# A diffusion-trunk layer on one core: modulation moved from GpSimd to ScalarE, after the turn, and its weights streamed through a ring shared with W_qkv

### Which function is being tuned?

```python
mod = silu_c @ ada_w[i] + ada_b[i]          # (1, 1024) @ (1024, 6144)
mod_c = silu_cc @ ada_w[i] + ada_b[i]
sh1, sc1, g1, sh2, sc2, g2 = jnp.split(mod[:, None, :], 6, axis=-1)
csh1, csc1, cg1, csh2, csc2, cg2 = jnp.split(mod_c, 6)
u = x * (1 + sc1) + sh1                     # x: 2048 x 1024, 16 tiles of 128 tokens
uc = h * (1 + csc1) + csh1                  # ctx: 256 x 1024, 2 tiles
...
z = t @ w_qkv                               # w_qkv: 1024 x 1536, for u and for uc
q = (apply_rope(q, cos, sin) * scale)       # latent tokens only
k = apply_rope(k, cos, sin)
kc = the k columns of uc @ w_qkv            # no rotation for context tokens
```

### What was edited?

The separate `modulation` stage is gone; its work is done in `projection`. Ten 1 MB pieces (eight of ada_w, now 256 columns each, and two of W_qkv) and then four more of W_qkv are loaded by one queue into a ring of six homes, whose memory is later used by tiles of the pipeline. The modulation stays on chip: TensorE sums it into two rows, turns these rows, and VectorE keeps them as `mod_t` with features on partitions. ScalarE modulates the turned tile in eight activations of 128 x 128 with scale and bias per partition, into `u_all`, and `u_hi` and `u_lo` are made from that. GpSimd no longer modulates. The pieces of W_qkv are split between the first steps of the pipeline. The zero padding of the key and value scratch is stored by ScalarE's queue at step 18 of the pipeline, before the last tile's heads are split, in place of at the start; cos and sin are loaded by SyncE's queue behind the weights.

```diff
-def modulation(nc, d, io, scratch, const, wqkv_hi, wqkv_lo):
...
@@ -181,6 +97,24 @@
     NB = 2
     NBLK = d.QKV // BANK
     MC = 4 * d.D // d.NT
+    EC = BANK // 2
+    NA, NW = 2 * d.D // EC, d.QKV // EC
+    EB, ES = 4, 6
+    W_ORDER = (4, 5, 0, 1, 2, 3)
+    SEQ = [("a", 0), ("a", 1), ("a", 2), ("w", 0), ("a", 3), ("a", 4), ("a", 5), ("w", 1), ("a", 6), ("a", 7)]
+    SEQ += [("w", m) for m in range(2, NW)]
+    AT = {piece: i for i, piece in enumerate(SEQ)}
+    HOME = list(range(ES)) + list(range(ES - 1)) + list(range(len(SEQ) - 2 * ES + 1))
...
+        pair = sb("u_and_x", [P, 2, d.D])
+        u_all = pair[:, 0, :].rearrange("p (k n) -> p k n", k=d.KD)
+        x_in = [sb("x_in0", [P, d.D])[:], pair[:, 1, :]]
         u_hi = [sb(f"u_hi{b}", [P, d.KD, P], F32R) for b in range(2)]
         u_lo = [sb(f"u_lo{b}", [P, d.KD, P], F32R) for b in range(2)]
...
+        early = sb("first_ring", [P, EB, d.KD * EC])
+        ring = [early[:, b, :].rearrange("p (k n) -> p k n", k=d.KD) for b in range(EB)]
+        more = sb("first_more", [P, d.KD, EC])
+        ring += [more[:], pair[:].rearrange("p a n -> p (a n)").rearrange("p (k n) -> p k n", k=d.KD)]
+        ada_raw = ring[0]
+        q_split = early[:, 1, :].bitcast(F32R).rearrange("p (h a n) -> p h a n", a=2, n=d.DH)
+        qt_out = early[:, 2, :].rearrange("p (h n) -> p h n", n=P)
+        rot_b = early[:, 3, 0:ROT].rearrange("p (h n) -> p h n", n=d.DH)
+        v_split = early[:, 3, ROT:ROT + 2 * d.G * d.DH].bitcast(F32R).rearrange("p (g a n) -> p g a n", a=2, n=d.DH)
+        late = sb("late", [P, 2 * d.D])
+        mod = late[0:2, :]
+        k_split = late[:, 0:d.D].bitcast(F32R).rearrange("p (g a b n) -> p g a b n", a=2, b=2, n=d.DH)
+        kt_out = late[:, d.D:2 * d.D].rearrange("p (g a n) -> p g a n", a=2, n=P)
+        c_in = sb("c_in", [P, 2, d.KD])
+        mod_t = sb("mod_t", [P, 2, d.KD, 2])
+        zero = sb("zero", [P, P])
...
+        def first_cols(n):
+            at = (1 - n // (NA // 2)) * d.D + n % (NA // 2) * EC
+            return slice(at, at + EC)
...
+            sp.dma_start(c_in[:, 0, :], io["c"][0].rearrange("(p k) -> p k", k=d.KD)).then_inc(c_loaded, 16)
+            sp.dma_start(c_in[:, 1, :], io["c_ctx"].rearrange("(p k) -> p k", k=d.KD)).then_inc(c_loaded, 16)
+            sp.dma_start(mod, io["ada_b"][0:1, 0:2 * d.D].broadcast_to([2, 2 * d.D])).then_inc(bias_loaded, 16)
+            for i, (kind, n) in enumerate(SEQ):
+                if i >= ES:
+                    earlier, m = SEQ[i - 1 - HOME[:i][::-1].index(HOME[i])]
+                    sp.wait_ge(first_summed if earlier == "a" else w_lo_done, m + 1)
+                cols = first_cols(n) if kind == "a" else slice(W_ORDER[n] * EC, (W_ORDER[n] + 1) * EC)
+                sp.dma_start(ring[HOME[i]], (ada if kind == "a" else wq)[:, :, cols]).then_inc(early_loaded[HOME[i]], 16)
+                if (kind, n) == ("a", 0):
+                    load(0, 0)
+                if (kind, n) == ("a", 7):
+                    sp.wait_ge(first_summed, SEQ[ES - 1][1] + 1)
+                    load(1, 1)
+                if (kind, n) == ("w", 2):
+                    load(2, 0)
+            for table in ("cos", "sin"):
+                sp.dma_start(const[table][:], io[table].rearrange("(t p) h -> p t h", p=P)).then_inc(tables_loaded, 16)
...
+                if isinstance(n, int) and n == 0:
+                    sp.wait_ge(w_lo_done, NW)
                 wait(sp, ada_added, d.KD * n)
...
-            pool.wait_ge(rows_ready, 1)
-            def modulate(s, b):
-                r = 0 if is_latent(s) else 2
-                pool.wait_ge(x_loaded[b], 16 * ((s - b) // 2 + 1) if isinstance(s, int) else
-                             16 * (S0 // 2 + 1) + 8 * (s - S0 - b))
-                pool.tensor_tensor(x_in[b][:], x_in[b][:], rows[:, r, :], ALU.mult).then_inc(scaled, 1)
-                pool.wait_ge(scaled, s + 1)
-                pool.tensor_tensor(x_in[b][:], x_in[b][:], rows[:, r + 1, :], ALU.add).then_inc(modulated, 1)
-            modulate(0, 0)
...
+            act.wait_ge(c_loaded, 32)
+            act.activation(c_act[:], c_in[:], ACT.Silu).then_inc(c_ready, 1)
+            def convert_hi(m):
+                i, cols = AT["w", m], slice(W_ORDER[m] * EC, (W_ORDER[m] + 1) * EC)
+                act.wait_ge(early_loaded[HOME[i]], landed(i))
+                act.activation(wqkv_hi[:, :, cols], ring[HOME[i]], ACT.Copy).then_inc(w_hi_done, 1)
+            def store_pads():
+                act.wait_ge(zeroed, 1)
+                for t in (0, d.NT + 1):
+                    act.dma_start(scratch["kt"][:, :, :, t * P:(t + 1) * P].rearrange("p g s n -> p (g s) n"),
+                                  copies(zero[:], 1, 2 * d.G)).then_inc(pads_stored, 16)
+                    act.dma_start(scratch["v"][t], copies(zero[:], 1, d.G)).then_inc(pads_stored, 16)
...
                     act.wait_ge(x_turned, s + 1)
+                    if isinstance(s, int) and s == 0:
+                        act.wait_ge(mod_done, 2)
+                    wait(act, u_lo_done, s)
+                    st = 0 if is_latent(s) else 1
+                    for k in range(d.KD):
+                        last = act.activation(u_all[:, k, :], ps_x[:, k, :], ACT.Identity, scale=mod_t[:, 0, k, st:st + 1],
+                                              bias=mod_t[:, 1, k, st:st + 1])
+                    last.then_inc(u_done, 1)
+                    act.wait_ge(u_done, s + 1)
+                    apart(act, const["carried"])
                     wait(act, projected, blocks_before(s - 1))
-                    act.activation(u_hi[b][:], ps_x[:], ACT.Copy).then_inc(u_hi_done, 1)
+                    act.activation(u_hi[b][:], u_all, ACT.Copy).then_inc(u_hi_done, 1)
+                    if isinstance(s, int) and s <= 1:
+                        convert_hi(s + 2)
...
+                if isinstance(s, int) and s == 1:
+                    convert_hi(4)
+                    convert_hi(5)
+                if isinstance(s, int) and s == S1:
+                    store_pads()
+            convert_hi(0)
+            convert_hi(1)
...
-            dve.wait_ge(rows_loaded, 64)
-            dve.tensor_scalar(rows[:, 0:4:2, :], rows[:, 0:4:2, :], 1.0, None, ALU.add).then_inc(rows_ready, 1)
+            dve.memset(zero[:], 0.0).then_inc(zeroed, 1)
+            def convert_lo(m):
+                i, cols = AT["w", m], slice(W_ORDER[m] * EC, (W_ORDER[m] + 1) * EC)
+                dve.wait_ge(w_hi_done, m + 1)
+                dve.tensor_tensor(wqkv_lo[:, :, cols], ring[HOME[i]], wqkv_hi[:, :, cols].bitcast(F32),
+                                  ALU.subtract).then_inc(w_lo_done, 1)
+            dve.wait_ge(bias_loaded, 16)
+            for n in range(NA):
+                cols = first_cols(n)
+                dve.wait_ge(first_summed, n + 1)
+                dve.tensor_tensor(mod[:, cols], ps_q[0:2, n % 2 * BANK:n % 2 * BANK + EC], mod[:, cols],
+                                  ALU.add).then_inc(first_ready, 1)
+                if n == 2:
+                    convert_lo(0)
+                if n == 5:
+                    convert_lo(1)
+            for part in range(2):
+                dve.wait_ge(first_turned, 4 * (part + 1))
+                dve.tensor_scalar(mod_t[:, part], ps_t[part][:, 0, 0:2 * d.KD].rearrange("p (k s) -> p k s", s=2),
+                                  1.0 - part, None, ALU.add).then_inc(mod_done, 1)
...
-                        dve.tensor_tensor(u_lo[b][:], ps_x[:], u_hi[b][:].bitcast(F32), ALU.subtract).then_inc(u_lo_done, 1)
+                        dve.tensor_tensor(u_lo[b][:], u_all, u_hi[b][:].bitcast(F32), ALU.subtract).then_inc(u_lo_done, 1)
+                        if isinstance(s, int) and s == 0:
+                            convert_lo(2)
...
+                if isinstance(s, int) and s == 1:
+                    for m in range(3, NW):
+                        convert_lo(m)
...
+            def turn_first(n):
+                pe.wait_ge(first_ready, n + 1)
+                for h in range(2):
+                    k = 2 * (n % (NA // 2)) + h
+                    cols = slice(first_cols(n).start + h * P, first_cols(n).start + (h + 1) * P)
+                    last = pe.transpose(ps_t[n // (NA // 2)][:, 0, 2 * k:2 * k + 2], mod[:, cols], const["ident"][0:2, 0:2])
+                last.then_inc(first_turned, 1)
+            def sum_first(n):
+                i = AT["a", n]
+                pe.wait_ge(early_loaded[HOME[i]], landed(i))
+                wait(pe, first_ready, n - 1)
+                for k in range(d.KD):
+                    last = pe.matmul(ps_q[0:2, n % 2 * BANK:n % 2 * BANK + EC], c_act[:, :, k], ring[HOME[i]][:, k, :],
+                                     start=(k == 0), stop=(k == d.KD - 1))
+                last.then_inc(first_summed, 1)
             def turn_x(s, b):
-                pe.wait_ge(modulated, s + 1)
-                wait(pe, u_lo_done, s)
```

(59 more changed lines are left out.)

### What did one profiled run look like?

The page is one execution under the profiler, slowest core; times in us unless marked ns, Lnnn a source line. Parts: engine busy times, 40 slices in busy tenths (PEclk is TensorE's granted clock), DMA queues, the critical chain, the costliest instruction groups (busy, mean ns, idle before and its releaser), DMA issues.

```text
span 3642.8 us, 48743 instructions
## 1 busy us (share of the span) xinstructions
PE 3433.2 (94%) x17312; PEld 2755.1 (76%) x17312; DVE 2050.1 (56%) x2364; ACT 1499.9 (41%) x1836; POOL 867.1 (24%) x652
## 2 busy tenths in 40 slices
PE   4999779999999957999999999999999999999997
PEld 1888657777777736888888888888888888888885
DVE  2556466666666645555555555555555555555666
ACT  1222255555555512443343443443343433433442
POOL 2343124555555630000000000000000000000556
PEclk8999889999999978999999999999999999999999
DMA  7354532333333334566566566566566566566774
GB/s 244 121 177 150 189 106 84 100 94 96 98 100 93 96 118 139 185 207 208 182 208 199 176 209 202 184 207 207 185 207 197 180 209 198 184 207 203 248 271 144
DMA packets 340680, 620.61 MB, mean 170 GB/s; under 512 B 18276, under 2 KB 104324, under 8 KB 338564
## 3 DMA queue, kind: packets, MB, share of 16 engines
q1 hardware_dynamic: 313640, 569.69, 46.0%
q0 software_dynamic: 10080, 36.97, 4.4%
q10 hardware_dynamic: 16896, 13.11, 1.2%
HBM read 545.64 MB, written 74.09 MB: 170 GB/s over the span
## 4 chain that ended last, share of the span: by engine, by line
PE 57%; DVE 2%; POOL 1%; ACT 1%; issue 1%; DMA 0%; POOLq 0%; DVEq 0%; ACTq 0%
PE ps_a L1750 27%; PE ps_b L1750 27%; PE ps_et L1691 2%; DVE w_lo L1118 1%; POOL rstd L1447 0%; ACT w_hi L1115 0%; PE ps_i L1681 0%; DVE stats L1578 0%; DMA xg<-tok_scr,index 0%; POOL tile L1453 0%; DMA spare<-res_scr,index_near 0%; POOL tile L1451 0%; POOL spare L1451 0%; POOL spare L1453 0%; DVE y L1601 0%
## 5 line engine op out<-in xcount | busy, mean ns | idle before, releaser
L1118 DVE TENSOR_TENSOR w_lo<-raw,w_hi 128x2048 fp32r<-128x2048 f32 x384 | 896.7, 2335 | 971.1 <-ACT w_hi L1115 971.1
L1115 ACT ACTIVATE w_hi<-raw 128x2048 fp32r<-128x2048 f32 x384 | 735.6, 1916 | 1275.3 <-PE ps_a L1750 676.6
L1519 POOL DMA_INDIRECT res_scr<-y,index_out x30 | 67.0, 2233 | 1604.3 <-DVE y L1572 1484.8
L1750 PE MATMUL ps_b<-w_hi,xt_hi 128*128 128x512 f32 x1024 | 402.7, 393 | 0.0
L1750 PE MATMUL ps_a<-w_hi,xt_hi 128*128 128x512 f32 x1024 | 400.2, 391 | 0.0
L1750 PE MATMUL ps_b<-w_hi,xt_lo 128*128 128x512 f32 x1024 | 399.4, 390 | 0.0
L1750 PE MATMUL ps_b<-w_lo,xt_hi 128*128 128x512 f32 x1024 | 399.2, 390 | 0.0
L1750 PE MATMUL ps_a<-w_hi,xt_lo 128*128 128x512 f32 x1024 | 398.9, 390 | 0.0
L1750 PE MATMUL ps_a<-w_lo,xt_hi 128*128 128x512 f32 x1024 | 398.4, 389 | 0.0
L886 DVE TENSOR_TENSOR pt_lo<-ps_pt,pt_hi 128x512 fp32r<-128x512 f32 x320 | 219.2, 689 | 154.1 <-ACT pt_hi L788 152.1
L740 POOL TENSOR_SCALAR prob<-prob,inv 128x641 f32<-128x641 f32 x256 | 201.2, 808 | 345.4 <-DVE inv L879 345.4
(11 more groups left out here) (237 smaller groups left out, 6396.1 us busy)
## 6 DMA issues: line engine op xcount, KB each, us to landing
raw<-in_moe_w SPq DMA_DIRECT2D x192, 2048.0 KB, 7.9
k_in<-kt_scr SPq DMA_DIRECT2D x64, 384.0 KB, 4.2
ada_raw<-in_ada_w SPq DMA_DIRECT2D x16, 1024.0 KB
qt_scr<-qt_out SPq DMA_DIRECT2D x16, 1024.0 KB, 4.6
q_in<-qt_scr SPq DMA_DIRECT2D x64, 256.0 KB, 3.6
v_in<-v_scr SPq DMA_DIRECT2D x64, 192.0 KB, 3.7
ada_raw<-in_ada_w SPq DMA_DIRECT2D x4, 2048.0 KB, 17.4
x_in<-in_x SPq DMA_DIRECT2D x16, 512.0 KB, 5.7
```

Of the source, the lines that this page charges most:

```text
L1115: eng.activation(self.w_hi[b][:], src, ACT.Copy).then_inc(self.w_hi_done, 1)
L1118: eng.tensor_tensor(self.w_lo[b][:], src, self.w_hi[b][:].bitcast(F32), ALU.subtract).then_inc(self.w_lo_done, 1)
L1519: pool.indirect_dma_start(scratch["res"], bass.IndirectOffsetOnAxis(ap=index_out[s][:], axis=0), y[:, s, :], None, compute_op=ALU.add).the ...
L1750: last = pe.matmul(acc[:, s, :], x[:, k0 + k, rows], w[b][:, k, :], start=(first and k == 0 and i == 0), stop=(stop and k == KH - 1 and i ...
```

### How fast was the old version?

| | before |
|---|---|
| median of 3 runs | 3643.97 us |
| the profiled execution | 3644.52 us |
| its span in the profile | 3642.8 us |
| TensorE busy | 3433.2 us (94%) |
| VectorE, ScalarE, GpSimd busy | 2050.1, 1499.9, 867.1 us |
| mean granted TensorE clock | 0.972 of full speed |
| `modulation`, until its last store is issued | 0 to 55.1 us |
| first matmul of the projection (context tile 0) | 80.0 us |
| last activation of the projection on ScalarE | ends about 434.8 us |
| first instruction of `attention` on ScalarE's queue | 439.2 us |
| splitting of one 1 MB piece of W_qkv | 1.91 us ScalarE, then 2.29 us VectorE |

### What happened to the run time?

Change in run time: -0.48%.

| | before | after |
|---|---|---|
| median | 3644.67 us (5 runs, 3643.18 to 3645.76) | 3626.12 us (5 runs, 3623.88 to 3632.62) |
| ratio after / before, 95% interval | | 0.9952 [0.994, 0.9965] |
| span of the profiled execution | 3642.8 us | 3622.2 us |
| context tile 1's block begins on TensorE | 90.80 us | 65.87 us |
| first latent block begins | 96.74 us | 73.31 us |

The changed kernel is 18.5 us faster by the medians. The profiled execution after is the fastest of its five runs, so its span, 20.6 us shorter, shows a little more than the medians do. Nearly all of it, 19.6 us, is there when `attention` begins.

The account below looks back on a forecast made before the run. The prediction took TensorE to bound the latent steps and weight loading to bound the start. From 3644 us it took 22 us for the earlier start and added 6 us for padding stores: 3627 us, range 3614 to 3639.

Parts of the forecast that it names:

- The latent steps are bound by TensorE: Latent steps, first 440 us: TensorE busy 20.6 of 20.6 us, so relieving GpSimd gains nothing and the step stays near 20.6 us.
- The eight activations: ScalarE's modulation of each tile: estimated at 2 to 2.5 us per tile, fitting into ScalarE's idle time.
- The road to slower that was named: Inside latent steps: activations near 5 us delay VectorE, 2 us in each of 16, about 3656 us; chance of slower 0.04.
- The new bound is the loading: Program start: loads at 274 GB/s land at about 60 us, splitting follows, first latent projection begins at about 68 us.
- Before the change, the first latent projection begins at 90.8 us: Program start before the change: the reference point from which the start's gain, 22 us net, was counted.
- A colder TensorE: First latent projection after the change: TensorE is colder there, costing 1 us of the start's gain.
- The padding holds ScalarE's queue: End of the latent steps: padding stores ahead of the last tile's split cost 3 to 9 us, likely 6.
- The sum, 3644 - 22 + 6: Whole kernel: time before, less the start's gain, plus the padding's cost, about 3627 us.

### Why was the prediction right, and where it was right for the wrong reason?

The forecast was 3627 us with a range of 3614 to 3639, and the kernel took 3626.12 us. The main cause is the start of the program. Context tile 1's block begins 24.9 us sooner (65.87 against 90.80 us) and the first latent block 23.4 us sooner (73.31 against 96.74 us); the latent steps keep their 20.5 us, and 4 us are given back at the stage's tail. The parts were run by themselves. In the kernel before with its padding late, keeping the modulation on chip and letting ScalarE apply it brought that block from 90.82 to 77.17 us and the time from 3648.73 to 3638.68 us. The ring and the splitting of W_qkv between the first steps brought the block on to 65.87 us and the time to 3626.12 us. So of the start's gain about 14 us are the way of the modulation and 11 us the overlap of the loading stage with the pipeline, taken in this order; the overlap was not run without the other.

- *The latent steps are bound by TensorE and stay near 20.6 us.* Right. Sixteen stores of v, one a step, span 307.0 us before and 307.2 us after. The reason held too: between 112 and 390 us TensorE was busy throughout in both kernels, while GpSimd's work fell from 105.9 to 45.6 us and ScalarE's rose from 79.4 to 118.9 us, and neither moved the step. The eight activations took 2.9 us a tile, more than the 2 to 2.5 us estimated, and TensorE did not wait for them. The road to slower that was named, a longer chain inside a step, was therefore not taken. Its price of 2 us in each of 16 steps would have made about 3659 us by the terms of the sum, where 3656 was given.
- *The new bound is the loading: the last piece lands at about 60 us, its splitting and the high and low parts of the first latent tile (tile 2) follow, so the first latent projection begins at 68 us.* This is the step that failed, in its mechanism and in its number: that block began at 73.31 us. The rate of the loads was the mean of a window of before, 274 GB/s, which takes in the end of its loading stage, 23 GB/s from 49 us on, while it moved 373 GB/s from 20 to 30 us; the new queue moved 348 to 356 GB/s from 20 to 40 us, and in a run where GpSimd waited for the last piece it had landed by 53.55 us. In place of the loads, the order of work on the engines held the start. Three subtractions of W_qkv on VectorE, 6.68 us together, stand ahead of context tile 0's k split (the low half of its k heads), for which TensorE waited 7.81 us, and then context tile 1's block takes 7.1 us ahead of the first latent one; the prediction counted neither. Taking two high parts from ScalarE changed nothing (3626.62 us), while shortening those subtractions as well moved context tile 1's block from 66.97 to 60.94 us and the time to 3620.14 us. The subtractions shortened alone were not run; ScalarE's half of the split was done at 61.44 us and VectorE's began at 64.31, so by an estimate from these two rows they alone would begin that block at most 2.9 us sooner. The Trainium skill, "PSUM — Partial Sum Buffer", section "Engine vs sequencer instructions", says that VectorE's queue is strictly first in, first out; the trace agrees, as the 0.68 us split, for which ScalarE's half was ready at 61.44 us, ran only when the three subtractions ahead of it had ended.
- *Before the change, the first latent projection begins at 90.8 us.* That row was misread. It is context tile 1's block; the first latent one began at 96.74 us. So the start was forecast to move by 22.8 us, from 90.8 to 68, and the first latent block moved by 23.4 us, from 96.74 to 73.31. Both ends were about 5.5 us too early, and that the difference came out is luck: loads counted 6 us too late or more, two pieces of engine work left out and a misread row cancelled.
- *A colder TensorE, one at a lower clock, costs 1 us.* Somewhat low: it was about 1.5 us. After the 7.8 us wait, context tile 1's block ran at first with the clock at the lower of its two levels, 1.2 and not 2.4 GHz (a mean of 0.59 granted between 65 and 70 us), and it took 7.1 us from its first matmul to the turn behind it, where before the change it took 5.6 us.
- *The padding holds ScalarE's queue ahead of the last tile's split, 3 to 9 us, likely 6.* The mechanism was right and the size too large. With the padding moved late alone, the split began at 429.34 in place of 425.22 us, 4.1 us, and the time rose by 3.1 us. With the padding moved from step 18 to step 3 of the changed kernel's pipeline the tail's gap closed and the time fell to 3622.19 us, though the intervals of the two ratios overlap.
- *The sum, 3644 - 22 + 6.* By the traces, in spans, it is 3643 - 23.4 + 4, which is 3623.6 us and near the profiled execution's 3622.2 us; the median of the five runs after the change lies 2.2 us above the time of that execution.

### What carries over to other kernels?

When a stage is folded into a pipeline, write down for each engine what stands in its queue ahead of the instruction that the busiest engine waits for next; a piece of setup work that is needed later can hold a small result that is needed now. A transfer rate for a new queue should be read from a stretch in which something is always left to load, and a gain that agrees with the forecast does not prove its cause: shorten the suspected work and see whether the start moves. Stores that must be issued at some time belong where their queue's engine has slack, which the last step of a stage rarely has: the same four issues cost 4.1 us there and made TensorE wait 1.5 us in an early step.

### What did the runs show that was not expected?

- Waits of 2.2 and 2.8 us left TensorE's clock at its upper level, and a wait of 7.8 us did not. The windows of before, and of after (length, busy time of TensorE, its weight loads, VectorE, ScalarE and GpSimd, then the granted clock, the DMA share and GB/s), show the granted clock beside what TensorE had done:

```profile
85.00:90.00 5.00, 2.60 (x16) 2.04 (x14) 2.69 (x3) 1.82 (x3) 2.55 (x2) 1.00 0.27 66
90.00:95.00 5.00, 4.59 (x22) 3.88 (x23) 1.40 (x2) 0.60 (x1) 2.52 (x1) 1.00 0.74 249
```

```profile
60.00:65.00 5.00, 0.00 (x0) 0.00 (x0) 4.99 (x3) 4.88 (x11) 0.00 (x0) 0.73 0.03 13
65.00:70.00 5.00, 4.87 (x16) 4.04 (x17) 1.23 (x1) 1.00 (x2) 0.00 (x0) 0.59 0.65 213
```

  The Trainium skill, "TensorE: Matmul & The Clock Gate", section "HAM oscillation — how this bites in real kernels", describes waits for data that let the clock fall back; the trace agrees, here with a wait for VectorE. A wait of 3.36 us in the changed kernel, for ScalarE's first activations and just behind one of 0.29 us, also ended at the lower level: from 45 to 50 us the granted clock was 0.52.

```profile
47.22 1.94 PE L521 MATMUL ps_x<-ident,u_and_x 128*128 128x128 f32 x8 [3.36 <-ACT u_and_x L366]
```

- GpSimd's casts and VectorE's subtractions may slow each other. With two high parts of W_qkv on GpSimd and VectorE's last low parts shortened, one cast of 128x2048 took 1.89 us, while VectorE's subtraction of the same size beside it took 3.72 us in place of 2.29, and its next one, of 128x1024, beside the other cast, 2.59 in place of 1.23. With the same casts and the low parts whole, VectorE kept its 2.29 us and the two casts took 6.71 us together. No run took the two apart, and the cause stays open.
- In the kernel before, 1.5 MB of padding stores ran beside the read back of the modulation rows and cost it nothing: the rows were ready at 67.53 us with it and at 67.54 us without it.
